# Fourteen modulation tiles moved between the tiles of the input projection, and the sum of squares of x moved from TensorE to VectorE

## The diff under test

Of the 48 `w_mod` tiles of the page stage 36 stay there, fourteen are taken one by one behind the first fourteen tiles of `w_in`, and the gaps `qc` and `lat` take two each instead of three (46 in the gaps). The order of the six vectors stays. `TURN[0]` moves from page 7 to page 8 and `TURN[1]`, where x is modulated, from page 12 to page 14. The third vector is finished inside the input projection instead of before it, so its copy, its turn and its output move behind the projection. For the norm of x, ScalarE squares two blocks at a time into two buffers, VectorE adds the eight pairs into `xacc`, and TensorE sums over partitions with two matmuls instead of 16, behind the keys of page 2.

```diff
-        MODS = (1, 1, 2, 4) + (3, 3, 4) * 4
+        MODS = (1, 1, 2, 3) + (2, 3) * 5 + (2, 2)
+        Z_MODS = 14
...
-        GAPS = dict(start=2, pool=2, qc=3, lat=3, kn16=2, ...
+        GAPS = dict(start=2, pool=2, qc=2, lat=2, kn16=2, ...
...
-        feed_mods(3 * KD)
+        feed_mods(sum(MODS))
         for k in range(KD):
             feed(rows(w_in, k, 0, w_in.shape[1]), w_in.shape[1], ends="z")
+            feed_mods(k < Z_MODS)
... # ScalarE, page AT_X
-                    for k in range(KD):
-                        if k >= 3:
-                            act.wait_ge(s["x_ss"], k - 2)
-                        act.activation(xsq[k % 3][:, :], xT[:, k, :], ACT.Square).then_inc(s["x_sq"], 1)
+                    for b in range(KD // 2):
+                        if b >= 2:
+                            act.wait_ge(s["x_added"], b - 1)
+                        act.activation(xsq[b % 2][:, :, :], xT[:, 2 * b:2 * b + 2, :], ACT.Square).then_inc(s["x_sq"], 1)
... # ScalarE: mod_row(2) behind the copy of u instead of ahead of the key norms
... # VectorE, page AT_X
-                    dve.wait_ge(s["x_ss"], KD)
+                    dve.wait_ge(s["x_sq"], 1)
+                    dve.tensor_copy(xacc[:, :, :], xsq[0][:, :, :]).then_inc(s["x_added"], 1)
+                    for b in range(1, KD // 2):
+                        dve.wait_ge(s["x_sq"], b + 1)
+                        dve.wait_ge(s["x_added"], b)
+                        dve.tensor_tensor(xacc[:, :, :], xacc[:, :, :], xsq[b % 2][:, :, :], ALU.add).then_inc(s["x_added"], 1)
+                    dve.wait_ge(s["x_ss"], 1)
... # VectorE: mod_out(2) behind lat_ready instead of behind the pages
... # TensorE, page AT_X
-                        pe.wait_ge(s["x_sq"], k + 1)
-                        pe.matmul(B[7][:, 0:XC], ones[:, :], xsq[k % 3][:, :], start=(k == 0), stop=(k == KD - 1)).then_inc(s["x_ss"], 1)
+                    ins.then_inc(s["x_turned"], 1)
... # TensorE, behind key_heads of page AT_X
+                if j == AT_X:
+                    pe.wait_ge(s["ones_ready"], 1)
+                    pe.wait_ge(s["x_added"], KD // 2)
+                    for i in range(2):
+                        ins = pe.matmul(B[7][:, 0:XC], ones[:, :], xacc[:, i, :], start=(i == 0), stop=(i == 1))
+                    ins.then_inc(s["x_ss"], 1)
-            mod_turn(2)
... # TensorE, input projection, behind the matmuls of tile k
                 ins.then_inc(s["tile_used"], 1)
+                mods_(k < Z_MODS)
... # TensorE
             gap("pool")
+            mod_turn(2)
```

More of the change, by code:

```diff
@@ L111, in hybrid_step @@
         xtok = sb("xtok", [P, 2, BLK])
-        RG = region(2 * BLK * 4)
-        xsq = [sb(f"xsq{j}", [P, XC], at=RG + 1088 * j) for j in range(3)]
+        RG = region(2 * 2 * XC * 4)
+        xsq = [sb(f"xsq{j}", [P, 2, XC], at=RG + 2 * XC * 4 * j) for j in range(2)]
         g1tok = sb("g1tok", [P, 2, BLK], at=RG)
-        modrow = [sb(f"modrow{s}", [P, BLK]) for s in range(2)]
+        RM = region(2 * BLK * 4)
+        modrow = [sb(f"modrow{s}", [P, BLK], at=RM + BLK * 4 * s) for s in range(2)]
+        xacc = sb("xacc", [P, 2, XC], at=RM)
         RQ = region(H * KVL * 4)
@@ L202, in hybrid_step @@
         page_full = [sem(f"page_full{j}") for j in range(NPG)]
-        names = """c_loaded pages_loaded x_loaded ident_loaded wk_loaded small_loaded tile_used idx_ready ones_ready cs_zero st_ready cs_ready x_sq x_turned
+        names = """c_loaded pages_loaded x_loaded ident_loaded wk_loaded small_loaded tile_used idx_ready ones_ready cs_zero st_ready cs_ready x_sq x_added x_turned
             xtok_ready x_ss rx_ms rx_sd x_normed cache_turned cache_T kn_done kn_sq kn_red modrow_ready mod_turned mod_out a1_ready h_dve h_act kv_ready
@@ L233, in hybrid_step @@
         AT_X = 2
-        MODS = (1, 1, 2, 4) + (3, 3, 4) * 4
+        MODS = (1, 1, 2, 3) + (2, 3) * 5 + (2, 2)
+        Z_MODS = 14
         TURN = [next(j + 1 for j in range(NPG) if sum(MODS[:j + 1]) >= KD * (i + 1)) for i in range(2)]
-        assert len(MODS) == NPG and sum(MODS) == 3 * KD and TURN[0] > AT_X
-        GAPS = dict(start=2, pool=2, qc=3, lat=3, kn16=2, kn17=2, kn18=2, wkturn=2, qturn=2, qabs=4, s=4, sp=4, spb=4, pts=4, ptp=3,
+        assert len(MODS) == NPG and TURN[0] > AT_X and TURN[1] < NPG and 3 * KD <= sum(MODS) + Z_MODS < 4 * KD
+        GAPS = dict(start=2, pool=2, qc=2, lat=2, kn16=2, kn17=2, kn18=2, wkturn=2, qturn=2, qabs=4, s=4, sp=4, spb=4, pts=4, ptp=3,
                     olat=3, heads=2)
-        assert sum(GAPS.values()) == 3 * KD
+        assert sum(GAPS.values()) + sum(MODS) + Z_MODS == NG * KD
         mod_at = [0]
@@ L389, in _ @@
                     ins.then_inc(s["h_act"], 1)
-            mod_row(2)
             act.wait_ge(s["rk_ms"], 1)
@@ L406, in _ @@
             ins.then_inc(s["u_ready"], 1)
+            mod_row(2)
             act.wait_ge(s["z_ms"], 1)
@@ L554, in _ @@
                     modulate_x()
-            mod_out(2)
             def key_norms(a, b):
@@ L603, in _ @@
             rope(ln, cosO[0:NT, :, :], sinO[0:NT, :, :], ln).then_inc(s["lat_ready"], 1)
+            mod_out(2)
             dve.wait_ge(s["qc_turned"], 1)
@@ L800, in _ @@
                 if j == AT_X:
-                    pe.wait_ge(s["ones_ready"], 1)
                     pe.wait_ge(s["x_loaded"], 32)
@@ L806, in _ @@
                         ins = pe.matmul(pair[2][h * HALF_AT:(h + 1) * HALF_AT, a, b * P:(b + 1) * P], xT[:, k, 0:HALF_AT], ident[:, :], start=True, stop=True)
-                        if k == KD - 1:
-                            ins.then_inc(s["x_turned"], 1)
-                        pe.wait_ge(s["x_sq"], k + 1)
-                        pe.matmul(B[7][:, 0:XC], ones[:, :], xsq[k % 3][:, :], start=(k == 0), stop=(k == KD - 1)).then_inc(s["x_ss"], 1)
+                    ins.then_inc(s["x_turned"], 1)
                 if j == TURN[0]:
```

## The computation

```python
mod = jax.nn.silu(c) @ w_mod + b_mod                      # w_mod: 2048 x 12288
sh1, sc1, g1, sh2, sc2, g2 = jnp.split(mod[:, None, :], 6, axis=-1)
h = rms_norm(x, norm1) * (1.0 + sc1) + sh1
z = h @ w_in                                              # w_in: 2048 x 1856
c_q, c_kv, k_r, u = jnp.split(z, SPLITS, axis=-1)
...                                                       # attention over 16 cache pages of 128, pooling mixer
x = x + g1 * (jnp.concatenate([attn_o, pool_o], axis=-1) @ w_out)
h = rms_norm(x, norm2) * (1.0 + sc2) + sh2
f = (jax.nn.silu(h @ w_gate) * (h @ w_up)) @ w_down
return x + g2 * f
```

## The kernel as it stood

| | before |
|---|---|
| time, median of 3 runs | 864.99 us (862.17 to 866.2) |
| the profiled execution: its time, and its span on the slowest core | 864.6 us, 862.6 us |
| moved by DMA | 283.91 MB, mean 329 GB/s over the span |
| busy: TensorE (PE), VectorE (DVE), ScalarE (ACT) | 674.2, 80.6, 75.4 us |
| chain of waits that ended last | DMA 63%, PE 34% |
| mean granted TensorE clock of the 8 cores | 0.869 to 0.903 |

### Its profile

The page is one execution under the profiler, slowest core; times in us unless marked ns, Lnnn a source line. Parts: engine busy times, 40 slices in busy tenths (PEclk is TensorE's granted clock), DMA queues, the critical chain, the costliest instruction groups (busy, mean ns, idle before and its releaser), DMA issues.

```text
span 862.6 us, 6759 instructions; the slowest of 8 cores (854.7 to 862.6 us)
## 1 busy us (share of the span) xinstructions
PE 674.2 (78%) x2971; PEld 217.0 (25%) x2971; DVE 80.6 (9%) x159; ACT 75.4 (9%) x145; POOL 25.1 (3%) x41
## 2 busy tenths in 40 slices
PE   2898878979999986899988877777866566666656
PEld 1342322323335332428213111111111122111111
DVE  0141111230021402100002000000000000000001
ACT  1231111310020210200001000000000000000000
POOL 6300000000000000000000000000000000000000
PEclk9998977878877989576997888888899999999999
DMA  8999999999899999998999999999999999999996
GB/s 265 327 337 339 340 339 334 341 338 334 269 302 311 336 337 342 339 335 284 313 346 340 345 337 346 340 338 338 344 341 344 337 342 341 343 338 338 339 340 229
DMA packets 41068, 283.91 MB, mean 329 GB/s; under 512 B 5435, under 2 KB 5596, under 8 KB 9040
## 3 DMA queue, kind: packets, MB, share of 16 engines
q1 hardware_dynamic: 38832, 276.48, 94.9%
q0 software_dynamic: 1392, 3.60, 1.4%
q10 hardware_dynamic: 816, 3.41, 1.2%
HBM read 282.98 MB, written 0.53 MB: 329 GB/s over the span
## 4 chain that ended last, share of the span: by engine, by line
DMA 63%; PE 34%; DVE 1%; ACT 1%; issue 0%; SPq 0%; DVEq 0%
DMA ring<-in_w_mod 20%; DMA ring<-in_w_down 17%; DMA ring<-in_w_up 14%; DMA ring<-in_w_gate 9%; PE pair L748 6%; PE pair L829 4%; PE pair L789 4%; PE pair L1052 4%; PE pair L831 3%; PE pair L1006 3%; DMA ring<-in_w_out 2%; PE pair L978 1%; PE pair L810 1%; PE pair L773 1%; PE pair L772 1%; PE pair L960 1%
## 5 line engine op out<-in xcount | busy, mean ns | idle before, releaser
L1052 PE MATMUL pair<-ring,h2T 128*36 128x512 f32 (+2 forms) x768 | 188.6, 623 | 70.0 <-DMA ring<-in_w_up 36.5
L748 PE MATMUL pair<-ring,cs 128*32 128x512 f32 x768 | 120.9, 738 | 48.4 <-DMA ring<-in_w_mod 48.4
L1006 PE MATMUL pair<-ring,aT 128*36 128x512 f32 (+1 forms) x336 | 80.4, 599 | 49.4 <-DMA ring<-in_w_down 49.4
L1052 PEld LDWEIGHTS pair<-ring,h2T 128*36 128x36 f32 (+1 forms) x768 | 43.3, 120 | 211.6 <-DMA ring<-in_w_up 75.7
L789 PE MATMUL pair<-wk,latT 128*128 128x512 f32 x128 | 68.4, 684 | 0.0
L748 PEld LDWEIGHTS pair<-ring,cs 128*32 128x32 f32 x768 | 21.1, 121 | 127.3 <-DMA ring<-in_w_mod 71.1
L1006 PEld LDWEIGHTS pair<-ring,aT 128*36 128x36 f32 (+1 forms) x336 | 16.5, 113 | 112.1 <-DMA ring<-in_w_down 86.1
L829 PE MATMUL pair<-ring,xT 128*51 128x512 f32 (+1 forms) x128 | 37.1, 659 | 0.0
L507 DVE TENSOR_REDUCE rk<-sqk 128x8 f32<-128x1024 f32 (+1 forms) x19 | 23.2, 1218 | 146.9 <-ACT sqk L356 146.9
L789 PEld LDWEIGHTS pair<-wk,latT 128*128 128x128 f32 x128 | 27.3, 225 | 30.7 <-issue 30.5
L1006 PE MATMUL pair<-ring,mixT 128*36 128x512 f32 (+1 forms) x128 | 29.0, 601 | 2.7 <-DMA ring<-in_w_out 2.6
(11 more groups left out here) (235 smaller groups left out, 330.3 us busy)
## 6 DMA issues: line engine op xcount, KB each, us to landing
ring<-in_w_mod SPq DMA_DIRECT2D x96, 1024.0 KB, 24.6
ring<-in_w_gate SPq DMA_DIRECT2D x44, 1024.0 KB, 25.3
ring<-in_w_up SPq DMA_DIRECT2D x44, 1024.0 KB, 25.4
ring<-in_w_down SPq DMA_DIRECT2D x42, 1024.0 KB, 26.3
ring<-in_w_out SPq DMA_DIRECT2D x16, 1024.0 KB, 16.8
ring<-in_w_in SPq DMA_DIRECT2D x16, 928.0 KB, 22.5
ring<-in_w_q_b SPq DMA_DIRECT2D x3, 1024.0 KB, 8.5
xT<-in_xT ACTq DMA_DIRECT2D x2, 1040.0 KB, 23.2
```

What stands on the lines that cost most here:

```text
L748: ins = pe.matmul(B[6 + i % 2][32 * j:32 * j + 32, :], cs[:, k, :], w[:, j * BLK:(j + 1) * BLK], start=(k == 0), stop=(k == KD - 1), tile_ ...
L1006: ins = pe.matmul(pair[1][h * HALF_AT:h * HALF_AT + M, a, :], lhsT, w[:, j * BLK:(j + 1) * BLK], start=first, stop=last)
L1052: ins = pe.matmul(out, rows_of(h2T[:, k, :], k == 0), w[:, i, h * w_:(h + 1) * w_], start=(k == 0), stop=(k == KD - 1))
```

## A guess before measuring

The prediction took the kernel as bound by the weight stream, at about 338 GB/s. Regaining the 6.9 us lost in the input projection gave 865.0 - 6.9 = 858.1 us; it predicted 858.0 us, range 855.0 to 861.5 us.

## On the chip

Change in run time: -0.49%.

| | before | after |
|---|---|---|
| time, median of 9 runs | 864.99 us (861.78 to 866.2) | 860.7 us (858.01 to 861.86) |
| ratio, with its 95% interval | | 0.9951 (0.993 to 0.9972) |
| the profiled execution: its time, and its span on the slowest core | 864.6 us, 862.6 us | 861.54 us, 859.6 us |
| chain of waits that ended last | DMA 63%, PE 34% | DMA 78%, PE 20% |

A forecast was written before the change was run, and what follows sets the result against it.

The forecast's parts named there:

- the sign and the mechanism: Input projection becomes bound by the weight stream and no longer fills the ring; faster by over 0.5% given 0.82.
- the costs per tile: Input projection: a tile with its filler costs TensorE 3.78 + 51.0 / 44 = 4.94 us, against 5.9 us of traffic.
- about level with the stream: Page stage: losing twelve fillers removes about 14 us of TensorE work and 37 us of traffic; TensorE had waited 18.9 us.
- way to a slower kernel: Page stage bound by its ScalarE and VectorE chain, projection starting with a full ring: about 868 us; slower given 0.05.
- this loss is passed on to the end in full: Projection's 6.9 us of lost stream counts whole, as by 305 us the ring is empty and TensorE waits for fillers.
- the stalls around 390 to 430 us stay: Stalls around 390 to 430 us, like those at the start and the end, were to stay; no size given.
- The prediction's 6.9 us: Lost stream from 200 to 260 us, at 323, 274 and 301 against 338 GB/s; to be gained nearly whole.
- 3.78 us per projection tile: TensorE's cost of an input projection tile, from 245.57 to about 249.4 us, against 2.8 us for its 950 KB to arrive.
- off the path: Page stage: the new sum of squares takes matmuls from TensorE and helps there, but no gain in time was counted.

## Review

### Why the prediction had the sign and the mechanism right and the gain too large

- **The main cause** of the 4.3 us (864.99 to 860.7 us, ratio 0.9951) is the new order of the tiles, as far as the runs show. With the order alone, and the old sum of squares, the ratio is 0.9947 (0.9928 to 0.9966). In the input projection the weight tiles no longer wait for TensorE to free one of the nine slots of the ring that they pass through: from 200 to 280 us the eight cores lost 8.8 us of stream on average before and 0.7 us after. (Lost stream is a window's width times 1 - rate / 340 GB/s.) What isn't explained is that the new sum of squares alone, in the old order, gave nearly as much (see the last point). So the order is enough for the gain; that it is needed wasn't shown.
- **Right: the costs per tile.** The prediction gave 4.94 us of TensorE to a projection tile with a filler, less than the 5.9 us of their traffic; 4.96 us were measured, and TensorE then waits 9.0 us for `w_in` tiles in the projection. It said that the page stage would be about level with the stream; TensorE's wait for fillers there fell from 18.9 to 3.5 us, and the stream stayed full there. Its way to a slower kernel, a page stage held up by ScalarE and VectorE, did not come: on the slowest core of each profile TensorE began the projection at 149.9 us (188.9 before), and it waited 1.2 us for ScalarE there.
- **Too large: the step "this loss is passed on to the end in full".** The prediction turned the projection's missing traffic into time one for one. TensorE waits for the last of the sixteen parts of a tile, which sixteen DMA engines move; call its delay behind the mean of the sixteen the lag. Before the change, the first part of the stall only held back the engines that were ahead: the lag was 3.3 us ahead of the stall and 0.9 us after it, and the tile behind the projection landed at 232.6 us, no later than the 233.3 us after the change. After the change the lag grows to 4.8 us, against 1.7 us before, at the last tile ahead of the long TensorE stretch of the attention part (53 us, from 357 us on before and from 352 us on after). So of 8.8 - 0.7 = 8.1 us of stream saved, 4.8 - 1.7 = 3.1 us stood as lag, and that tile landed 355.2 - 350.2 = 5.0 us earlier.
- **Wrong: "the stalls around 390 to 430 us stay".** The loss from 380 to 440 us rose from 1.9 to 5.8 us, although TensorE's stretch takes 53.0 us in both kernels. The engines that are ahead fill the nine slots sooner and stop, and the others catch up. That is the same lag paid back, and not a second cost: from 200 to 440 us the lost stream fell from 11.2 to 7.1 us, and the tile at the end of the stretch, with a lag of 0.7 and 0.8 us, landed 4.6 us earlier. This is near the 4.3 us of the medians. In the two profiled executions the cores ended 3.5 us earlier on average; the 1.1 us lost behind that tile weren't traced. The run that shows the mechanism made the load of one tile, some 20 us ahead of that stretch, wait until the tile two before it had landed from all engines. The stream then lost 3.6 us at that point, the lag fell from 4.8 to 1.2 us, the next tiles landed no later (350.0 against 350.2 us), the loss in the attention part fell to 1.6 us, and the ratio was 0.9936 (0.9921 to 0.995).
- **Luck in the size.** The prediction's 6.9 us stop at 260 us; over 200 to 280 us the core that it read lost 8.9 us. Passed on in full, that would have been a forecast of about 856 us. The sum that was too short and the passing on that was too generous partly cancelled, and 860.7 us still lies in the range that ends at 861.5 us.
- **Taken for fixed: 3.78 us per projection tile.** (The start and end that the prediction gives for it are 3.83 us apart; from the start of one tile to that of the next it is 3.78 us.) That is the cost at a granted clock of 0.81, which all eight cores had in the profile that was read. In a second profile of the same kernel on another chip six cores had 1.00 in the projection, took 3.13 us per tile, lost at most 0.6 us of stream from 200 to 285 us, and ended at 849.0 to 854.3 us; the two at 0.81 ended at 855.8 and 859.1 us. Over three profiles of the old order, six cores at 0.81 lost 9.3 us and ended at 857.3 us on average, and the other 18 lost 0.7 us and ended at 852.4 us; 16 cores of the new order lost 0.4 us and ended at 852.5 us. So the 8.8 us of the first profile belong to the order and the clock together. The time is that of the slowest core, so the old order is paid for by whichever core is caught at 0.81. The new order keeps the stream full at either clock: six cores of the changed kernel had 0.81 for the first 56 us of the projection and lost at most 0.5 us there.
- **The sum of squares** was called off the path. On top of the new order it adds nothing that the runs can see. Alone, in the old order, it gave 0.9957 (0.9937 to 0.9976), which was not expected and whose cause is open; the plain medians, 860.05 and 862.7 us, put it at 0.9969.

### What to carry to other kernels

A dip in the traffic is time only as far as the slowest DMA engine is held up: before a dip is priced, look at how far apart the parts of one tile land, and at when the next tile that something waits for is complete. A loss that is removed in one stage can come back in the next stop as the engines draw level, so count lost stream up to a tile at which the lag is the same before and after. Where a stage uses tiles a little more slowly than they arrive, putting cheap tiles between its costly ones removes the stall. On eight cores, read the stage on every core and at every granted clock that it is seen with, since the slowest core sets the time.

### What the runs showed of the hardware

- The sixteen parts of a 1 MB tile landed over 2.6 us at the start and over some 8 us after some 350 us of unbroken stream; one pause of about 3.6 us closed the gap to 1.8 us. Time without a stop isn't all that counts: in the feed-forward part of the changed kernel the stream ran on for some 400 us, and the lag grew only from 1.2 us (tile 129) to 2.6 us (tile 259). Why it grows faster in the first 350 us is open.
- Beside the two levels of TensorE's clock, 1.2 and 2.4 GHz (0.50 and 1.00 in the records), there are long stretches at 0.81, broken only by records of 0.50 of some 3 to 17 us. One lasted from about 124 to 284 us in the kernel before, others from about 45 to 206 us in the changed kernel and from about 460 to 625 us in the feed-forward part. They fall on some pairs of cores and not on others of the same execution, and differently in two executions of one kernel. A projection tile takes 3.13 us at 1.00 and 3.78 us at 0.81.
- The Trainium skill (TensorE: Matmul & The Clock Gate, "Part 1: The HAM clock gate") names a third state of 13/16, or 81.2%, from a peak-current limit, and says that it takes a whole die. The level agrees with the 0.81 here. The reach does not: cores 6 and 7 had 0.81 from 200 to 240 us while cores 4 and 5 of the same die had 1.00.
